# A depthwise convolution shared between VectorE and GpSimd, and recurrence gates on four quarters of TensorE

**Trace summary.** One profiled execution on the slowest core, in us unless ns is written; L12 is line 12 of the kernel. 1 busy time (PEld: TensorE's weight loads), 2 busy tenths in 40 slices (PEclk: granted clock), 3 DMA queues, 4 the chain that ended last, 5 costly groups with the idle time before them and its releaser, 6 DMA issues.

```text
span 972.0 us, 16301 instructions
## 1 busy us (share of the span) xinstructions
PE 893.5 (92%) x6198; PEld 498.3 (51%) x6199; DVE 394.6 (41%) x853; ACT 244.6 (25%) x394; POOL 115.8 (12%) x226
## 2 busy tenths in 40 slices
PE   3899999899879999999999948999987999999996
PEld 2444444445456656565656635447544544555453
DVE  2379999934652222222222234476254111111112
ACT  2312446322411111111112113046231111111112
POOL 2300000200021111111111130000002111111110
PEclk9999999999959999999999978999999999999999
DMA  9992497577589899989999984484467999999994
GB/s 350 347 380 91 165 356 259 198 278 283 193 343 392 316 425 424 416 315 417 384 429 421 394 318 173 170 310 191 173 227 276 400 425 403 425 422 428 422 428 174
DMA packets 68316, 314.46 MB, mean 324 GB/s; under 512 B 4668, under 2 KB 5088, under 8 KB 51888
## 3 DMA queue, kind: packets, MB, share of 16 engines
q1 hardware_dynamic: 54608, 275.78, 71.6%
q0 software_dynamic: 8992, 29.75, 8.4%
q10 hardware_dynamic: 4672, 8.30, 2.4%
HBM read 299.35 MB, written 14.47 MB: 323 GB/s over the span
## 4 chain that ended last, share of the span: by engine, by line
PE 50%; DMA 25%; DVE 18%; issue 3%; SPq 2%; ACT 2%; POOL 0%; DVEq 0%; ACTq 0%; POOLq 0%
PE ps L782 17%; DVE arena L1083 9%; PE ps L795 9%; PE ps L601 7%; DMA weight_ring<-in_exp_w_up 5%; DMA weight_ring<-in_exp_w_down 4%; DMA weight_ring<-in_exp_w_gate 4%; PE ps L851 3%; PE ps L889 3%; DMA hT<-in_exp_w_down 2%; DMA arena<-in_exp_w_up 2%; DMA arena<-in_exp_w_gate 2%; DMA weight_ring<-in_ev_w_in 2%; PE ps L567 2%; SPq L363 2%
## 5 line engine op out<-in xcount | busy, mean ns | idle before, releaser
L782 PE MATMUL ps<-weight_ring,arena 128*64 128x256 f32 x1792 | 201.5, 383 | 5.6 <-issue 3.3
L782 PEld LDWEIGHTS ps<-weight_ring,arena 128*64 128x64 f32 x1792 | 141.2, 138 | 73.4 <-issue 22.0
L1380 DVE TENSOR_TENSOR arena<-arena,ps 128x128 f32<-128x128 f32 x78 | 18.9, 284 | 252.0 <-PE ps L782 252.0
L567 PE MATMUL ps<-hT,weight_ring 128*128 128x512 f32 x256 | 114.8, 605 | 2.4 <-DMA weight_ring<-in_ev_w_in 2.1
L795 PE MATMUL ps<-weight_ring,arena 128*64 128x512 f32 x448 | 102.3, 597 | 2.5
L1083 DVE SCALAR_TENSOR_TENSOR arena<-arena,par 128x512 f32<-128x512 f32 x132 | 94.8, 749 | 4.0 <-DVE arena L1114 0.7
L1767 ACT ACT_TABLE_LOAD x39 | 50.0, 1283 | 131.2 <-issue 130.9
L567 PEld LDWEIGHTS ps<-hT,weight_ring 128*128 128x128 f32 x256 | 48.2, 192 | 67.1 <-issue 63.3
L782 PE MATMUL ps<-arena 128*64 128x256 f32 x704 | 78.0, 379 | 0.0
L501 PE MATMUL ps<-weight_ring,cond 128*32 128x128 f32 x1536 | 54.8, 304 | 22.0 <-DMA weight_ring<-in_ada_w 12.2
L601 PE MATMUL ps<-weight_ring,arena 128*128 128x512 f32 x160 | 70.7, 596 | 1.0 <-DVE arena L1530 0.5
(11 more groups left out here) (329 smaller groups left out, 887.4 us busy)
## 6 DMA issues: line engine op xcount, KB each, us to landing
weight_ring<-in_ada_w SPq DMA_DIRECT2D x24, 2048.0 KB, 14.8
weight_ring<-in_exp_w_gate SPq DMA_DIRECT2D x22, 2048.0 KB, 10.2
weight_ring<-in_exp_w_up SPq DMA_DIRECT2D x22, 2048.0 KB, 10.5
weight_ring<-in_exp_w_down SPq DMA_DIRECT2D x22, 2048.0 KB, 10.9
arena<-in_exp_w_gate SPq DMA_DIRECT2D x10, 2048.0 KB, 10.6
hT<-in_exp_w_down SPq DMA_DIRECT2D x10, 2048.0 KB, 10.9
arena<-in_exp_w_up SPq DMA_DIRECT2D x10, 2048.0 KB, 10.8
weight_ring<-in_ev_w_in SPq DMA_DIRECT2D x4, 2048.0 KB, 19.7
```

The source lines that it names most:

```text
L567: last = mm(ps[:, m % 4, :], wide(slot)[:, k, P * j:P * j + P], hT[:, k, :], start=(k == 0), stop=(k == KD - 1))
L782: last = mm(ps[64 * fh:64 * fh + 64, bank, 0:256], xgT[:, k % 4, 64 * (k // 4):64 * (k // 4) + 64], w[:, k, 256 * fh:256 * fh + 256], star ...
```

**Starting point.**

| | before |
|---|---|
| median of 3 runs | 971.71 us |
| profiled execution | 973.83 us |
| its span | 972.0 us |
| TensorE busy | 893.5 us (92%) |
| VectorE busy | 394.6 us (41%) |
| ScalarE busy | 244.6 us (25%) |
| GpSimd busy | 115.8 us (12%) |
| VectorE in the chain that ended last | 18%, of which 9% are the taps of line 1083 |

**Reference program.**

```python
def depthwise_conv(x, w, b, pad_left): ...      # per channel, over positions, zero padding
def rglru_coefficients(u, w_r, b_r, w_i, b_i, lam):
    uh = u.reshape(bsz, t, LRU_HEADS, LRU_HEAD_DIM)            # 8 heads of 64
    r = sigmoid(einsum('bthi,hij->bthj', uh, w_r) + b_r)
    i = sigmoid(einsum('bthi,hij->bthj', uh, w_i) + b_i)
    log_a = -LRU_C * r * softplus(-lam)
    return exp(log_a), sqrt(-expm1(2.0 * log_a)) * (i * u)
def conformer_conv_group(u, dw_w, dw_b, ln_g, ln_b):
    val, gate = split(u, 2, axis=-1)
    v = depthwise_conv(val * sigmoid(gate), dw_w, dw_b, CONF_WIDTH // 2)
    return silu(layernorm(v, ln_g, ln_b))
# recurrent_conv_mixer: xa, ga, ub = split(h @ w_in); u = conv4(xa);
# (scan in both directions * gelu(ga)) || conformer(ub), then one output projection
```

**Patch.** Convolution tile 1 is computed on GpSimd, each tap after the first a product into a spare buffer and an addition; tiles 0, 2 and 3 stay on VectorE, one after the other, each summed in PSUM bank 7 and written to SBUF by its last tap. The modulation products of that stage use bank 6 alone. ScalarE copies `u` with its two 64-partition halves exchanged, and a gate unit places its four products on all four 64x64 quarters of TensorE instead of on two of them. The places in `CONV_AT` are unchanged.

```diff
+        conv_tmp = ada_part[:, 0, :]
...
-                bank = 6 + n % 2 if bank is None else bank
+                bank = ADA_BANK[n] if bank is None else bank
...
-                    pe.wait_ge(s_u, jj + 1)
+                    pe.wait_ge(s_us, jj + 1)
...
-                    for g in range(2):
-                        for hf in (0, 64):
-                            last = mm(ps[hf:hf + 64, 4 + g, :], wbd[hf:hf + 64, g, d, jj, :], u[hf:hf + 64, jj, :],
-                                      start=True, stop=True)
+                    for hf in (0, 64):
+                        half = slice(hf, hf + 64)
+                        mm(ps[half, 4, :], wbd[half, 0, d, jj, :], u[half, jj, :], start=True, stop=True)
+                        last = mm(ps[64 - hf:P - hf, 5, :], wbd[half, 1, d, jj, :], cat[half, jj, :], start=True, stop=True)
...
-            pe.wait_ge(s_cvd, 1)
+            pe.wait_ge(s_cvd, 2)
...
             def conv_taps(count, m):
+                total = ps[:, CONV_BANK, :].rearrange("p (s n) -> p s n", s=2)
                 for _ in range(count):
-                    tiles = [j for j in conv_done if STEPS.index((VAL, j)) <= m and conv_done[j][0] < TAPS_C]
-                    if not tiles:
+                    n, before = conv_done
+                    if n == len(CONV_VECTOR) * TAPS_C:
                         return
-                    j = min(tiles, key=lambda j: conv_done[j][1])
-                    w, before = conv_done[j]
-                    if w:
+                    j, w = CONV_VECTOR[n // TAPS_C], n % TAPS_C
+                    if STEPS.index((VAL, j)) > m:
+                        return
+                    if w == 0:
+                        dve.wait_ge(s_v, j + 1)
+                    if n:
                         dve.wait_ge(s_dve, before)
+                    src, wc = vpad[:, j, :, w:w + CTX], par[:, C_DWW + JT * w + j:C_DWW + JT * w + j + 1]
+                    if w == 0:
+                        tap_done = v.tensor_scalar(total, src, wc, par[:, C_DWB + j:C_DWB + j + 1], ALU.mult, ALU.add)
                     else:
-                        dve.wait_ge(s_v, j + 1)
-                    conv_done[j] = [w + 1, mark(tap(cat[:, JT + j, :], vpad, w, C_DWW, C_DWB, j))]
+                        dst = total if w < TAPS_C - 1 else cat[:, JT + j, :].rearrange("p (s n) -> p s n", s=2)
+                        tap_done = v.scalar_tensor_tensor(dst, src, wc, total, ALU.mult, ALU.add)
+                    conv_done[:] = [n + 1, mark(tap_done)]
...
+                    act.wait_ge(s_u, j + 1)
+                    s.activation(cat[0:64, j, :], u[64:P, j, :], ACT.Copy)
+                    s.activation(cat[64:P, j, :], u[0:64, j, :], ACT.Copy).then_inc(s_us, 1)
...
-                        g.dma_start(wbd[64 * hf:64 * hf + 64, kind, d, :, :], src).then_inc(s_aux, 16)
+                        at = 64 * (hf if kind == 0 else 1 - hf)
+                        g.dma_start(wbd[at:at + 64, kind, d, :, :], src).then_inc(s_aux, 16)
...
+            def conv_tap(w):
+                total = cat[:, JT + CONV_POOL, :].rearrange("p (s n) -> p s n", s=2)
+                dst = conv_tmp.rearrange("p (s n) -> p s n", s=2) if w else total
+                col = C_DWW + JT * w + CONV_POOL
+                bias = None if w else par[:, C_DWB + CONV_POOL:C_DWB + CONV_POOL + 1]
+                ops = (ALU.mult,) if w else (ALU.mult, ALU.add)
+                link(g.tensor_scalar(dst, vpad[:, CONV_POOL, :, w:w + CTX], par[:, col:col + 1], bias, *ops))
+                if w:
+                    link(g.tensor_tensor(total, total, dst, ALU.add))
+            pool.wait_ge(s_v, CONV_POOL + 1)
+            for w in range(16):
+                conv_tap(w)
             pool.wait_ge(s_in, 9)
...                                             # the fill of unused rows, as before
+            for w in range(16, TAPS_C):
+                conv_tap(w)
+            pool.sem_inc(s_cvd, 1)
...
+ADA_BANK = [6, 5, 6, 7] + [6] * 8 + [7, 6, 7]
+CONV_BANK = 7
+CONV_VECTOR, CONV_POOL = (0, 2, 3), 1
```

More of the change, by code:

```diff
@@ L284, in build @@
         s_rms = sem("rms_ready")
+        s_us = sem("lru_conv_exchanged")
         s_sq1, s_sqr = sem("one_minus_square"), sem("square_root")
@@ L1090, in lru_conv @@
                 dve.sem_inc(s_u, 1)
-            conv_done = {j: [0, 0] for j in range(JT)}
+            conv_done = [0, 0]
             def conv_taps(count, m):
+                total = ps[:, CONV_BANK, :].rearrange("p (s n) -> p s n", s=2)
                 for _ in range(count):
-                    tiles = [j for j in conv_done if STEPS.index((VAL, j)) <= m and conv_done[j][0] < TAPS_C]
-                    if not tiles:
+                    n, before = conv_done
+                    if n == len(CONV_VECTOR) * TAPS_C:
                         return
-                    j = min(tiles, key=lambda j: conv_done[j][1])
-                    w, before = conv_done[j]
-                    if w:
+                    j, w = CONV_VECTOR[n // TAPS_C], n % TAPS_C
[4 more added lines that the diff above has]
+                    if n:
                         dve.wait_ge(s_dve, before)
-                    else:
-                        dve.wait_ge(s_v, j + 1)
-                    conv_done[j] = [w + 1, mark(tap(cat[:, JT + j, :], vpad, w, C_DWW, C_DWB, j))]
+                    src, wc = vpad[:, j, :, w:w + CTX], par[:, C_DWW + JT * w + j:C_DWW + JT * w + j + 1]
+                    if w == 0:
+                        tap_done = v.tensor_scalar(total, src, wc, par[:, C_DWB + j:C_DWB + j + 1], ALU.mult, ALU.add)
+                    else:
+                        dst = total if w < TAPS_C - 1 else cat[:, JT + j, :].rearrange("p (s n) -> p s n", s=2)
+                        tap_done = v.scalar_tensor_tensor(dst, src, wc, total, ALU.mult, ALU.add)
+                    conv_done[:] = [n + 1, mark(tap_done)]
             def one_minus_square(qd):
@@ L1143, in _ @@
                 if m - 1 in ADA_AFTER:
-                    read_columns(6 + ada[0] % 2)
+                    read_columns(ADA_BANK[ada[0]])
                     if ada[0] == 10:
@@ L1944, in _ @@
             row_in(mb[1], mod_dram[0][LAT, 0], s_g1)
-            pool.wait_ge(s_cvd, 1)
+            pool.wait_ge(s_cvd, 2)
             row_in(mb[2], mod_dram[0][CON, 2], s_nr)
```

**Estimate beforehand.** It took TensorE as nearly gapless where the change acts, with VectorE as full and about 2 us behind. Gate units 7 plus layer norm 2 minus bank wait 4 gave 5 us saved: 966.5 us, range 960.5 to 974.5.

**Outcome.** Change in run time: +0.92%.

The kernel after takes 980.92 us (median of 4 runs, 980.43 to 981.29) against 972.08 us for the kernel before beside it: a ratio of 1.0092, 95% interval 1.0075 to 1.011. It is 0.9% slower, where 966.5 us, a gain, was forecast.

The account below looks back on a forecast made before the run.

Parts of the forecast that it names:

- GpSimd's share: GpSimd's 61 convolution operations from about 80 to about 175 us, 1.5 us for each; twice its 0.61 us copy still fits.
- the way to the other side: Steps 7 to 10: GpSimd and VectorE delay each other, bank wait 8.5 us longer, end near 975 us; slower 0.22.
- The bank wait of 4 us: Tenth step's modulation product needs bank 6, which VectorE must read first: an estimated 4 us wait on TensorE.
- The 7 us of the gate units: Eight gate units on four quarters instead of two: 1.93 to about 1.05 us each, 7 us off TensorE.
- The waits at the layer norm: TensorE's two layer norm waits, 0.99 and 1.29 us, mostly go as convolution ends before the last projection: 2 us.
- The chain of taps: VectorE's remaining 93 taps, chained through PSUM at 0.78 us against 0.68 alternating, cost about 73 us instead of about 88.

**Why the prediction was wrong.**

**Main cause.** GpSimd's convolution reads SBUF for 105 us, and while it does, many of VectorE's operations with two SBUF inputs take longer, on the engine that bounds this stage. The lengthening sums to 13.6 us between 81 and 201 us, 10.8 of it on such operations and 2.8 on a small copy. With GpSimd's operations left out the first output projection, the end of the stage, started 13.9 us earlier and the kernel took 963.9 us instead of 980.9; the rest of that gain lies behind the stage and was not followed up. With GpSimd kept busy by 150 fills that read nothing, the lengthening of the two-input operations was absent and the kernel took 965.6 us. The Trainium skill, page SBUF — State Buffer, section "Who interferes with whom", says that a VectorE instruction with two SBUF inputs contends with a GpSimd instruction that reads SBUF and not with one that only writes; the trace agrees, 1366 ns for a 128x256 scan beside the convolution against 750 beside the fills.

**The step that failed: GpSimd's share was priced by GpSimd's own time alone.** The prediction asked whether 61 operations fit between 80 and 175 us and put nothing for them into its sum. They took from 81.87 to 186.93 us, and nothing waited for their end. What they cost stood on another engine, 13.6 us on VectorE. The prediction named this as the way to the other side: 14 operations between steps 7 and 10 late by 0.61 us each, 8.5 us, an end near 975 us; it gave slower a chance of 0.22. The mechanism was that, but the stretch was too short: between steps 7 and 10 (102 to 140.5 us) some 11 operations lost 4.8 us, and the loss went on through all of GpSimd's 105 us, up to 1.1 us on one operation and nothing on others. It should have stood in the sum.

**The bank wait of 4 us was too small, and mostly a symptom.** The prediction counted one wait, at the product after step 10; measured were 5.01 us there and 4.72 us at the product before it, and 3.0 us more because both then ran at the lower clock. With two of the products placed one projection step earlier the kernel still took 979.1 us: TensorE then waited 2.76 us for the exchanged copy and 4.95 us at another product. With GpSimd's convolution left out, 3.27 us of one bank wait remain, near what was forecast. A second bank for these products was not tried, so what the single bank costs beside GpSimd's convolution stays open.

**The 7 us of the gate units are right, and worth nothing alone.** A unit went from 1.87 to 1.02 us, 6.8 us in all. On the kernel before, the four quarters alone took 973.4 us against 972.7, within the interval of no difference: VectorE's last tap still ended at about 185.6 us and the mean that starts the layer norm waited 5.04 us for it. The gain of TensorE needs VectorE to finish earlier too.

**The waits at the layer norm did not go.** The sum counted 2 us for the convolution ending before the last projection. It ended at 192.87 us, after it. TensorE waited 1.64 us just before the mean, for a gelu on ScalarE that came behind VectorE's last gate operations (188.90 to 189.6 us), and 0.84 us after it. Without GpSimd's operations both waits vanish, so the step was right for the kernel that was imagined.

**The chain of taps was sized right.** The prediction said 0.78 us a tap; measured was 0.79 from start to start, and 43.8 us busy for 58 of them with or without GpSimd's work. The relief of 31 taps falls mostly in the first half, where VectorE then idles (5.55 us once, waiting for the next projection), since tiles 2 and 3 cannot start earlier; in the second half it still has 62 taps, 49 us.

**What to carry to other kernels.**

Work moved to an idle engine has a price on the engine it was taken from: here, beside 31 taps moved to GpSimd, VectorE lost 13.6 us on operations that nobody moved. Before such a move, list the bounding engine's operations with two SBUF inputs in that stretch, and keep its running sums in PSUM where possible: the taps here, with one input in SBUF and one in PSUM, took 756 ns with and without GpSimd's work. A faster engine that is not the one that ends the stage only waits longer, so both halves of such a change have to hold at once.

**What the runs showed of the hardware.**

- GpSimd's product of 128x512 values by a per-partition scalar took 1.57 us undisturbed and its addition 1.27 us, though its copy of the same size takes 0.61 us. The copy was a poor price for the product.
- The delay works both ways: beside VectorE's operations with two SBUF inputs the GpSimd product took up to 2.48 us (2.41 beside a scan).
- Not every operation is held up. A VectorE operation that began 0.12 us before a GpSimd addition kept its 0.69 us while the addition took 1.70 instead of 1.27; the next VectorE operation of the same form and size took 1.76 instead of 0.68.
- A small copy on VectorE (128x8, SBUF to SBUF) took 171 ns alone, 357 ns beside GpSimd's fills and 629 ns beside its convolution, so for this operation writes alone are enough.
- Four 64x64 products on four quarters ran together: a unit of eight passes took 1.02 us, where two quarters took 1.87.
- After idling 4.72 and 5.01 us TensorE ran the next 64 short matmuls at a granted clock of about 0.55 and 0.53, mostly its 1.2 GHz level, in 3.30 and 3.62 us instead of 1.95. Shorter pauses went either way: after 3.27 us, with GpSimd's convolution left out, they ran 1.95 us at a granted clock of 1.00; after 3.03 us, with the products moved as well, 3.00 us at 0.62.
